# Layer 1's eight mixing passes written out in place of a loop of two passes, in a two-layer hybrid decoder step

### What does this kernel compute?

```python
def odd_layer(x, c, k_past, v_past, norm_g, w_ada, b_ada, w_in, q_norm_g, k_norm_g,
              sb_offset, v_norm_g, w_s, b_s, w_out):
    shift, scale, gate = ada_modulation(c, w_ada, b_ada)
    h = rms_norm(x, norm_g) * (1.0 + scale) + shift
    qc, kc, vc, gc, ud, vd, gd = split_cols(h @ w_in, ODD_SIZES)
    qc = rms_norm(heads(qc), q_norm_g)
    kc = rms_norm(heads(kc), k_norm_g)
    ...
    oc = stick_breaking_sweep(qc, k_all, v_all, n_past, sb_offset).reshape(B, T, -1)
    oc = oc * jax.nn.silu(gc.astype(f32))
    u = jax.nn.gelu(ud.astype(f32))
    vn = rms_norm(jax.nn.gelu(vd.astype(f32)), v_norm_g)
    od = chunk_spatial_gate(...)
    od = od * jax.nn.silu(gd.astype(f32))
    mixed = jnp.concatenate([oc, od], axis=-1).astype(x.dtype) @ w_out
    return x + gate * mixed, kc, vc, vn
```

### What does the change do?

In three streams, the stand-alone pass 0, the loop over passes 1 to 6 and the stand-alone pass 7 become eight passes written one after another by a Python loop while the program is built. The order of the work on each engine stays as it was; all semaphore values and tile positions in these passes are now constants, and the `Chain` counts run straight through. SyncE's and GpSimd's loops are untouched.

```diff
@@ TensorE
-            l1b(0, 0)
-            with pe.Fori(0, 3) as n:
-                l1b(n * 2 + 1, 1)
-                l1b(n * 2 + 2, 0)
-            l1b(7, 1)
+            for i in range(8):
+                l1b(i, i % 2)
@@ ScalarE
             act.wait_ge(s("evac"), T_L1B)
-            l1b(0, 0)
+            for i in range(8):
+                l1b(i, i % 2)
             step.straight()
-            with act.Fori(0, 3) as n:
-                step.body(n, 0, 14)
-                l1b(n * 2 + 1, 1)
-                l1b(n * 2 + 2, 0)
-            step.end(3, 14)
-            l1b(7, 1)
@@ VectorE
-            l1b(0, 0)
+            for i in range(8):
+                l1b(i, i % 2, i == 7)
             step.straight()
-            with dve.Fori(0, 3) as n:
-                step.body(n, 0, 24)
-                l1b(n * 2 + 1, 1)
-                l1b(n * 2 + 2, 0)
-            step.end(3, 24)
-            l1b(7, 1, True)
             rows_kept(8)
```

### Where does the old version spend its time?

One profiled execution on the slowest core, in us unless ns is written; L12 is line 12 of the kernel. 1 busy time (PEld: TensorE's weight loads), 2 busy tenths in 40 slices (PEclk: granted clock), 3 DMA queues, 4 the chain that ended last, 5 costly groups with the idle time before them and its releaser, 6 DMA issues.

```text
span 2236.3 us, 45304 instructions
## 1 busy us (share of the span) xinstructions
PE 2116.0 (95%) x16847; PEld 1868.0 (84%) x16847; DVE 1156.1 (52%) x3617; ACT 605.5 (27%) x773; POOL 200.5 (9%) x319
## 2 busy tenths in 40 slices
PE   6789999999999999899789998999999999999997
PEld 2268888898888888899789996888888888888997
DVE  1543544435445356544452576776677677635332
ACT  1322222222121222322233423233232323324221
POOL 0000101101011011000000011111111111000110
PEclk9989999999999999999899999999999999999999
DMA  9977666566665766343422467798798788763441
GB/s 322 304 229 233 194 185 199 181 209 202 194 206 181 221 185 188 104 116 110 161 84 85 127 208 232 260 298 273 246 300 266 253 287 274 237 181 104 131 134 57
DMA packets 401524, 444.97 MB, mean 199 GB/s; under 512 B 17268, under 2 KB 307406, under 8 KB 399807
## 3 DMA queue, kind: packets, MB, share of 16 engines
q1 hardware_dynamic: 359270, 311.99, 45.4%
q0 software_dynamic: 32288, 122.12, 15.8%
q10 hardware_dynamic: 9810, 8.73, 1.2%
HBM read 416.18 MB, written 26.61 MB: 198 GB/s over the span
## 4 chain that ended last, share of the span: by engine, by line
PE 82%; DVE 9%; ACT 3%; DMA 3%; issue 3%; SPq 0%; DVEq 0%; ACTq 0%; POOLq 0%
PE pt L548 65%; PE m L548 15%; DVE arena L1733 2%; PE m L552 2%; ACT w_hi L971 2%; ACT arena L971 1%; DMA raw<-in_e_w_ada 1%; DVE w_lo L1349 1%; DMA arena<-in_o_k_norm_g 1%; PE pt L552 1%; DVE arena L1897 1%; DVE arena L1787 0%; DMA arena<-in_cache_k 0%; DVE arena L1468 0%; DVE act_lo L1429 0%
## 5 line engine op out<-in xcount | busy, mean ns | idle before, releaser
L548 PE MATMUL pt<-act_hi,w_hi 128*128 128x260 f32 x4384 | 911.9, 290 | 41.7 <-DVE w_lo L1349 13.3
L548 PE MATMUL pt<-act_hi,w_lo 128*128 128x260 f32 x4384 | 891.0, 285 | 0.0
L548 PE MATMUL pt<-act_lo,w_hi 128*128 128x260 f32 x4384 | 889.3, 285 | 0.0
L1349 DVE TENSOR_TENSOR w_lo<-raw,w_hi 128x1024 fp32r<-128x1024 f32 x274 | 335.7, 1225 | 850.3 <-ACT w_hi L971 849.3
L548 PEld LDWEIGHTS pt<-act_hi,w_hi 128*128 128x128 f32 x4384 | 683.7, 191 | 105.3 <-issue 85.4
L548 PEld LDWEIGHTS pt<-act_lo,w_hi 128*128 128x128 f32 x4384 | 684.5, 191 | 0.0
L548 PEld LDWEIGHTS pt<-act_hi,w_lo 128*128 128x128 f32 x4384 | 684.0, 191 | 0.0
L971 ACT ACTIVATE w_hi<-raw 128x1024 fp32r<-128x1024 f32 x274 | 289.9, 1058 | 1156.9 <-PE pt L548 1139.6
L1733 DVE CUSTOM_DVE_ANT_0 arena<-arena 128x128 f32<-128x128 f32 x1024 | 223.9, 287 | 44.6 <-DMA arena<-in_cache_k 44.0
L971 ACT ACTIVATE arena<-arena 128x1040 f32<-128x1040 f32 (+8 forms) x191 | 158.1, 837 | 192.9 <-DVE arena L1833 75.5
L548 PE MATMUL m<-raw,cond 128*9 128x512 f32 x768 | 130.1, 638 | 18.7 <-DMA raw<-in_e_w_ada 16.5
(11 more groups left out here) (169 smaller groups left out, 1135.5 us busy)
## 6 DMA issues: line engine op xcount, KB each, us to landing
arena<-in_cache_k POOLq DMA_DIRECT2D x128, 512.0 KB, 5.0
arena<-in_cache_v SPq DMA_DIRECT2D x128, 512.0 KB, 5.1
raw<-in_o_w_in SPq DMA_DIRECT2D x112, 512.0 KB, 5.7
raw<-in_e_w_in SPq DMA_DIRECT2D x98, 512.0 KB, 4.5
raw<-in_e_w_ada SPq DMA_DIRECT2D x96, 512.0 KB, 5.9
raw<-in_o_w_ada SPq DMA_DIRECT2D x96, 512.0 KB, 5.3
raw<-in_e_w_out SPq DMA_DIRECT2D x32, 512.0 KB, 3.9
raw<-in_o_w_out SPq DMA_DIRECT2D x32, 512.0 KB, 4.7
```

What stands on the lines that cost most here:

```text
L548: return pe.matmul(out, lhsT, rhs, start=start, stop=stop, skip_group_check=True)
L1349: tt(w_lo[:, b, :], raw[:, sl, :], w_hi[:, b, :].bitcast(F32), ALU.subtract)\
```

### What were the times without the change?

| | |
|---|---|
| time, median of 3 runs | 2234.89 us (2234.24 to 2239.43) |
| the profiled execution's own time | 2237.85 us |
| its span in the profile | 2236.3 us |
| instructions in the span | 45304 |
| PE busy | 2116.0 us (95%) |
| DVE busy | 1156.1 us (52%) |
| ACT busy | 605.5 us (27%) |
| POOL busy | 200.5 us (9%) |
| share of PE in the chain that ended last | 82% |
| share of "issue" in that chain | 3% |

### Faster or slower?

The edit hardly moved the run time (-0.41%).

| | before | after |
|---|---|---|
| median time | 2236.89 us (8 runs, 2231.92 to 2239.43) | 2226.79 us (8 runs, 2224.26 to 2231.7) |
| ratio to before | | 0.9959, 95% interval 0.9946 to 0.9971 |
| the profiled execution's own time | 2237.85 us | 2227.34 us |
| its span | 2236.3 us | 2225.8 us |
| instructions in the span | 45304 | 44741 |

A forecast was written before the change was run, and what follows sets the result against it. The prediction took TensorE to bound the kernel through all passes touched. From 2234.9 us it took 7.4 us for two jumps and 1.0 us for the clock, giving 2226.5 us, between 2221.5 and 2231.5.

The forecast's parts named there:

- Two jumps, 7.4 us off the path: TensorE's waits where the loop of three turns jumps back, after passes 2 and 4: writing passes out removes 3.64 + 3.78 us.
- VectorE has slack, and its own jumps fall beside TensorE's: nothing more: In the passes changed, VectorE has slack and its jumps back fall beside TensorE's, so removing them adds no gain.
- ScalarE: nothing: In the passes changed, ScalarE has slack and its jumps fall beside TensorE's, so removing them adds no gain.
- The clock, 1 us: First tile after a pass border takes 7.47 or 5.95 us; one clock drop fewer gives 1.5 us, counted as 1 us.
- The way to the other side, straight code that is brought in too slowly: Full DMA engines delay straight code, holding TensorE 3.7 us at each of seven borders: 2253 us; slower was given 0.04.

### Why was the prediction right in its sum and wrong in one reading?

**The main cause.** In the loop, TensorE stood idle for 7.4 us at the two jumps back (3.64 and 3.78 us), and VectorE for 9.8 us at the same two places. On TensorE the loop's body was longer than what the engine held, and its instructions came in anew behind each jump (13 packets of 16 KB a turn). Writing both engines' passes out removes both stalls. The changed kernel has no such gap on either engine and took 2226.79 us against 2236.89 us, ratio 0.9959 (0.9946 to 0.9971). Forecast were 2226.5 us. That the two times agree within 0.3 us is luck in part: the forecast took 8.4 us off 2234.9 us, a median of three runs, and measured were 10.1 us off 2236.89 us.

**Two jumps, 7.4 us off the path: right for the change as made.** Between the first unit of pass 1 and that of pass 7 the two traces differ by 10.20 us, of which 7.42 us are exactly the gaps.

**"VectorE has slack, and its own jumps fall beside TensorE's: nothing more": the step that failed.** As a term of the sum it was harmless, but it read an engine at rest as an engine of no account. With TensorE's passes alone written out, the kernel took 2234.64 us beside 2237.99 us (ratio 0.9991, 0.9978 to 1.0003), a gain of 3.35 us that isn't clear of noise, where 10 us were to be had; with VectorE's passes written out as well the ratio was 0.9944 (0.9928 to 0.9961), which lies clear of it. TensorE then waited 4.2 us (1.2, 0.6 and 2.4) behind the same two borders for results that VectorE could not give while it stood 5.2 us at its own jump. Writing out VectorE and ScalarE without TensorE is worth nothing: with TensorE alone kept in the loop the time was 2239.75 us beside 2237.99 us, ratio 1.0011 (1.0002 to 1.0021). Two stalls of 3.7 and 5 us lay one over the other; to remove one uncovers the other.

**ScalarE: nothing, right.** With only ScalarE left in its loop the kernel took 2227.93 us, ratio 0.9944 (0.9928 to 0.9961); the changed kernel beside it took 2228.79 us. Its branch records read 0.05 us, and no wait of ScalarE in these passes is put down to issue.

**The clock, 1 us: right in direction, too small.** Behind some borders the granted clock stands near 0.5 to 0.6, which is close to the 1.2 GHz level, for some 4 us, and the first unit of 48 products takes 7.5 us in place of 5.95. In the profile of the kernel before and in that of the one with TensorE looped, all four borders with a gap had the drop, and 6 of 10 without a gap. In the three profiles with TensorE and VectorE both written out, 9 of 21 borders had it (2, 3 and 4 of seven), and with TensorE alone written out 4 of 7. That is 5 drops in a profile against 3, and two drops of 1.5 us are 3 us. 7.4 + 3 = 10.4 us, beside 10.1, 10.0 and 10.8 us measured in three comparisons. What decides whether a border without a gap gets the drop was not found; the products ahead of it are the same ones in each pass. The mean granted clock of the whole span points the same way: 0.972 over the 33 runs of the kernel before that were taken beside the experiments, 0.975 to 0.977 in the three sets of runs with both written out, though the low clock inside the gaps themselves counts in it. The drops were counted in six profiles, and the intervals of the times (6.5 to 12 us for the first) would also hold the 7.4 us alone, so the size of this term is an estimate.

**The way to the other side, straight code that is brought in too slowly: not seen.** It would have given 2253 us. TensorE has no wait put down to issue in the changed kernel, with DMA shares of up to 1.15 at the borders. Its instructions are brought in all the same (11 packets of 16 KB in two passes), but in straight order this cost TensorE no time.

**Why these jumps are dear.** It is the length of the body. TensorE's jump back took 0.2 us in layer 0, whose body has about 1610 instructions, and 6.6 and 6.8 us in the mixing passes, with about 2870 (loads and products by their records, plus the listed waits and register operations). With the mixing body cut to about 1660 and all jumps kept, the branch took 0.21 us and the gap was gone. With layer 0's body brought to about 2570, its three jumps took 3.4 to 3.8 us. The instruction transfers in the traces show why. For the bodies of 1610 and 1660 instructions TensorE's instruction queue brought nothing in the second and third turn; for those of 2570 and 2870 it brought 11 to 13 packets of 16 KB in each turn behind a jump. So a jump to an instruction that the engine still holds is cheap, and one that goes back further has to wait for it. For VectorE no body was made shorter, so the same cause is argued there from the lengths and not tested.

The Trainium skill, page "Runtime: NRT & Kernel Launch", section "Instruction fetch mechanics", says that TensorE's instruction memory is 128 KiB or 2048 instructions and that of most other engines 32 KiB or 512. The traces agree with these sizes: on TensorE bodies of 1610 and 1660 were held, 2570 and 2870 were not, and VectorE's mixing body of well over 700 instructions (by their records) had the gap while its layer 0 bodies of some 130 to 160 and ScalarE's mixing body of some 150 had none. The same section says that a taken branch whose target isn't in the current window of two pages forces a fetch of the target. That a fetch follows is what these traces show, but a window of two pages, with the section's blocks of 256 instructions, isn't: TensorE jumped back over 1610 and 1660 instructions in 0.2 us with nothing fetched. The exact bound was not tried.

### What carries over to other kernels?

Look for waits put down to "issue" behind a jump back: they price the loop. Long branch records in TensorE's queue and instruction packets in every turn point at the same loops; here only loops with long bodies had them. Then look at what the other engines do at the same moment, because a stall hidden under another is worth nothing alone and takes back part of the gain if it is left (4.2 of 7.4 us here); here TensorE and VectorE had to be written out together, and ScalarE need not have been. A shorter body removed TensorE's gap as well (about 1660 instructions in place of 2870), but that kernel left work out, so it says nothing of the time to be gained that way.

### What did the runs show of the hardware?

- A taken branch on TensorE costs 0.2 us when the body is about 1610 or 1660 instructions, 3.4 to 3.8 us with about 2570 (DMA share 0.05 behind the first of these jumps), and 6.3 to 6.8 us with about 2870 at a share of 1.10.
- With bodies of 1610 and 1660 instructions no instruction packet came for TensorE in the second and third turn; with 2570 and 2870, 11 to 13 packets of 16 KB came in each. Straight code brought 11 packets in two passes, with no wait of TensorE put down to issue.
- TensorE's queue runs ahead of its products, and hid about 3 us of such a branch in the mixing passes; VectorE's branch record reads 0.06 us although 5 us of idle time follow it, so there the gap, not the record, shows the cost.
- The clock fell at each of the four borders with a gap in the two profiles of full kernels with TensorE looped, but also at about half of the borders that had none, and a drop cost 1.5 us.
